# Transposing the decayed keys of linear attention on VectorE, in squares of 32, instead of on TensorE

### What does this kernel compute?

```python
def step(s, inp):
    qc, kc, vc, gc = inp
    b = jnp.cumsum(gc, axis=1)
    o_inter = jnp.einsum('bchd,bhde->bche', qc * jnp.exp(b), s)
    diff = b[:, :, None] - b[:, None, :]
    decay = jnp.exp(jnp.where(causal[None, :, :, None, None], diff, -jnp.inf))
    a = jnp.einsum('bijhd,bjhd->bhij', qc[:, :, None] * decay, kc)
    o_intra = jnp.einsum('bhij,bjhe->bihe', a, vc)
    b_last = b[:, -1]
    s_new = jnp.exp(b_last)[..., None] * s + jnp.einsum('bchd,bche->bhde', kc * jnp.exp(b_last[:, None] - b), vc)
    return s_new, o_inter + o_intra
```

### What was edited?

VectorE transposes the decayed keys straight into `khn`, in 16 instructions of 32 partitions and 256 elements each: instruction (z, g) takes the squares of 32 by 32 from partitions 32z of `dq`, columns 32g of every token tile, and writes them to partitions 32g of `khn`, columns 32z. They follow the key product on VectorE. TensorE's six transposes per head and ScalarE's copy from PSUM to `khn` are gone, and the counts of the semaphores are one smaller per head. GpSimd's overwriting of `dq[:, 0]` waits for VectorE's transposes instead of TensorE's.

```diff
@@ GpSimd, diffs
-                    free = 8 * q + (SLOT_FREE[i] if l else i - 1)
-                    if free:
-                        pool.wait_ge(lv_mm, free)
+                    free = SLOT_FREE[i] if l else i - 1
+                    if free == 1:
+                        pool.wait_ge(kh_ready, q + 1)
+                    elif 7 * q + free > 1:
+                        pool.wait_ge(lv_mm, 7 * q + max(free - 1, 0))
@@ ScalarE, gla_head
-                act.wait_ge(lv_mm, 8 * q + 1)
-                nc.scalar.copy(khn[:], PS[:, 6:8, :]).then_inc(kh_ready, 1)
@@ VectorE, gla_head
                 nc.vector.tensor_tensor(dq[:, 0, :, :], dq[:, 0, :, :], kk, ALU.mult).then_inc(lv_prod, 1)
+                dve.wait_ge(lv_prod, c + 1)
+                if q:
+                    dve.wait_ge(ot_done, q)
+                for z in range(P // 32):
+                    for g in range(P // 32):
+                        ins = nc.vector.transpose(khn[32 * g:32 * g + 32].rearrange("p d (b i) -> p d b i", i=P)[:, :, :, 32 * z:32 * z + 32],
+                                                  dq[32 * z:32 * z + 32, 0].rearrange("p d (b i) -> p d b i", i=P)[:, :, :, 32 * g:32 * g + 32])
+                ins.then_inc(kh_ready, 1)
 
                 def keep(i):
 
-                    dve.wait_ge(lv_mm, 8 * q + i + 1)
+                    dve.wait_ge(lv_mm, 7 * q + i)
@@ TensorE, gla_head
-                def hats():
-
-                    pe.wait_ge(lv_prod, c + 1)
-                    if q:
-                        pe.wait_ge(yg_f, 2 * q)
-                    for d, blocks in ((0, (0, 2, 3)), (1, (1, 2, 3))):
-                        for b in blocks:
-                            ins = nc.tensor.transpose(PS[:, 6 + d, b * P:(b + 1) * P], dq[:, 0, d, b * P:(b + 1) * P], ident[:])
-                    ins.then_inc(lv_mm, 1)
-
                 def level(i):
                     pe.wait_ge(lv_prod, c + i + 1)
                     if i > 3:
                         pe.wait_ge(lv_acc, 7 * q + i - 3)
-                    elif i > 1:
-                        pe.wait_ge(kh_ready, q + 1)
+                    elif i > 1 and q:
+                        pe.wait_ge(yg_f, 2 * q)
                     elif q:
                         pe.wait_ge(lv_acc, 7 * q)
...
-                    unit_rows(n, 0, [nothing, keys, lv[1], lv[2]])
+                    unit_rows(n, 0, [nothing, diagonal, lv[1], lv[2]])
                     at = {5: lv[3], 10: fourth, 16: lv[5], 22: lv[6], 28: lv[7]}
                 else:
-                    unit_rows(n, 0, [nothing, nothing, keys, nothing])
+                    unit_rows(n, 0, [nothing, nothing, diagonal, nothing])
                     at = {2: levels(1, 2), 10: third, 18: levels(5, 6), 26: lv[7]}
```

More of the change, by code:

```diff
@@ L1117, in gla_head @@
                     level_exp(7)
-                act.wait_ge(lv_mm, 8 * q + (4 if l else 7))
+                act.wait_ge(lv_mm, 7 * q + (3 if l else 6))
                 nc.scalar.activation(dq[:, 0, :, 0:T], b2[:, :, 0:T], ACT.Exp, scale=1.0 / TEMP).then_inc(lv_exp, 1)
@@ L2530, in updates @@
                     ins.then_inc(u_done, 1)
-                def keys():
-                    diagonal()
-                    hats()
                 def levels(*some):
```

### Where does the old version spend its time?

The page is one execution under the profiler, slowest core; times in us unless marked ns, Lnnn a source line. Parts: engine busy times, 40 slices in busy tenths (PEclk is TensorE's granted clock), DMA queues, the critical chain, the costliest instruction groups (busy, mean ns, idle before and its releaser), DMA issues.

```text
span 2210.8 us, 29923 instructions
## 1 busy us (share of the span) xinstructions
PE 2194.7 (99%) x12317; PEld 1914.9 (87%) x12317; DVE 1391.8 (63%) x1924; ACT 919.2 (42%) x1388; POOL 209.3 (9%) x313
## 2 busy tenths in 40 slices
PE   8999999999999999999999999999999999999999
PEld 7888888888888888888888898888889899999997
DVE  6988822677666565586762277665237868677754
ACT  4322212567644454332222153222126766555442
POOL 0000000000432340000000000000000034330000
PEclk9999999999999999999999999999999999999999
DMA  9776522221212222355543236565332243346864
GB/s 327 213 234 189 182 95 96 78 77 41 94 59 78 84 68 79 112 172 171 174 150 110 98 111 196 179 185 170 109 97 82 64 130 115 115 133 188 243 186 157
DMA packets 300385, 300.86 MB, mean 136 GB/s; under 512 B 9648, under 2 KB 267288, under 8 KB 300248
## 3 DMA queue, kind: packets, MB, share of 16 engines
q1 hardware_dynamic: 299648, 298.69, 43.6%
q10 hardware_dynamic: 600, 0.25, 0.0%
HBM read 297.86 MB, written 1.05 MB: 135 GB/s over the span
## 4 chain that ended last, share of the span: by engine, by line
PE 91%; DVE 4%; ACT 2%; DMA 1%; issue 1%; POOL 0%; SPq 0%; ACTq 0%; DVEq 0%
PE PS L1952 14%; PE PS L1953 14%; PE PS L1958 14%; PE PS L1938 6%; PE PS L1940 6%; PE PS L1939 6%; PE PS L1972 5%; PE PS L1977 5%; PE PS L1973 5%; PE PS L2518 2%; PE PS L2595 1%; PE PS L2096 1%; PE PS L2092 1%; PE PS L2091 1%; PE PS L2052 1%; PE PS L2529 1%
## 5 line engine op out<-in xcount | busy, mean ns | idle before, releaser
L1216 DVE TENSOR_TENSOR WL<-raw,WH 128x1024 fp32r<-128x1024 f32 x392 | 474.3, 1247 | 335.1 <-ACT WH L737 334.8
L737 ACT CAST WH<-raw 128x1024 fp32r<-128x1024 f32 x392 | 392.2, 1047 | 370.0 <-PE PS L1940 259.5
L1952 PE MATMUL PS<-hH,WH 128*128 128x512 f32 (+1 forms) x1536 | 541.3, 363 | 0.6 <-DVE sg L1486 0.6
L1953 PE MATMUL PS<-hL,WH 128*128 128x512 f32 (+1 forms) x1536 | 538.1, 360 | 0.0
L1958 PE MATMUL PS<-hH,WL 128*128 128x512 f32 (+1 forms) x1536 | 335.0, 360 | 0.0
L1952 PEld LDWEIGHTS PS<-hH,WH 128*128 128x128 f32 x1536 | 290.1, 189 | 44.8 <-DVE sg L1486 1.0
L1953 PEld LDWEIGHTS PS<-hL,WH 128*128 128x128 f32 x1536 | 290.1, 189 | 43.7 <-issue 0.7
L1958 PEld LDWEIGHTS PS<-hH,WL 128*128 128x128 f32 x1536 | 263.9, 189 | 43.7
L1244 DVE SCALAR_TENSOR_TENSOR mraw<-mraw,cst 128x1024 f32<-128x1024 f32 x196 | 242.2, 1278 | 17.4 <-DMA mraw<-in_w_mod 15.3
L1938 PE MATMUL PS<-hidH,WH 128*128 128x512 f32 (+1 forms) x576 | 214.4, 372 | 0.0
L1939 PE MATMUL PS<-hidL,WH 128*128 128x512 f32 (+1 forms) x576 | 213.9, 371 | 0.0
(11 more groups left out here) (290 smaller groups left out, 3559.0 us busy)
## 6 DMA issues: line engine op xcount, KB each, us to landing
raw<-in_ffn_w SPq DMA_DIRECT2D x176, 512.0 KB, 5.2
mraw<-in_w_mod SPq DMA_DIRECT2D x132, 512.0 KB, 4.7
raw<-in_w_in SPq DMA_DIRECT2D x52, 1024.0 KB, 5.3
raw<-in_ffn_w SPq DMA_DIRECT2D x44, 1024.0 KB, 4.9
raw<-in_w_branch_attn SPq DMA_DIRECT2D x8, 1024.0 KB, 5.1
raw<-in_w_branch_gla SPq DMA_DIRECT2D x8, 1024.0 KB, 5.1
raw<-in_w_out SPq DMA_DIRECT2D x8, 1024.0 KB, 5.1
mfirst_b<-in_w_mod SPq DMA_DIRECT2D x8, 512.0 KB, 11.8
```

The costliest lines, as they stand in the source:

```text
L737: nc.scalar.copy(half(WH, n % 2, e, rows), half(raw, n % 2, e, rows)).then_inc(hi_ready, 1)
L1216: nc.vector.tensor_tensor(half(WL, n % 2, e, rows), half(raw, n % 2, e, rows), half(WH, n % 2, e, rows).bitcast(F32), ALU.subtract).then_i ...
L1952: mm(o, wh[:, kt, cols], rh[:, kt, 0:T], start=kt == 0, stop=False)
L1953: mm(o, wh[:, kt, cols], rl[:, kt, 0:T], start=False, stop=False)
```

### How long did it take before?

| quantity | value |
|---|---|
| time, median of 3 runs | 2213.15 us (2212.89 to 2213.57) |
| time of the profiled execution | 2212.61 us |
| its span | 2210.8 us |
| TensorE matmul busy | 2194.7 us, 99% |
| VectorE busy | 1391.8 us, 63% |
| ScalarE busy | 919.2 us, 42% |
| GpSimd busy | 209.3 us, 9% |
| share of the chain that ended last | TensorE 91%, VectorE 4%, ScalarE 2% |

### Faster or slower?

Change in run time: +2.1%.

| | before | after |
|---|---|---|
| time, median | 2213.15 us (2212.89 to 2213.78, 5 runs) | 2260.37 us (2259.16 to 2261.83, 5 runs) |
| ratio | | 1.0214, 95% interval 1.0204 to 1.0225 |
| span of the profiled execution | 2210.8 us | 2257.7 us |
| TensorE busy, idle (span less busy) | 2194.7, 16.1 us | 2206.7, 51.0 us |
| VectorE busy | 1391.8 us | 1445.6 us |

The change costs 47 us, 2.1%. In the two spans the difference is 46.9 us: 34.9 us more of idle time on TensorE and, although 48 transposes are gone, 12.0 us more of busy time.

The account below looks back on a forecast made before the run. TensorE, busy for 99% of the span, was taken to bound the kernel. The sum was 2213.15 - 7.5 (work and waits removed) + 24 (new waits) = 2229.65 us; predicted 2229 us, range 2217 to 2241.

Parts of the forecast that it names:

- The main cause: VectorE, between key product and first level product: sixteen in-order transposes per head, 5.3 us, make TensorE wait 3.4 us in head 1.
- 24 us of new waits: TensorE before level products: about 14 us over four heads of block 0, 10 us over four of block 1.
- the 0.8 us removed: TensorE's earlier wait at its own 48 transposes, 0.8 us, claimed to go away with them.
- the price of one transpose: VectorE, 256 elements in each of 32 partitions: about 0.33 us each, 5.3 us for a head's sixteen.
- The gain: TensorE without its 48 transposes: 6.7 us of its time and 0.8 us of waiting saved, 7.5 us.
- The other side: VectorE transposes of only 0.15 us, 2.4 us fitting before the first level, about 2208 us; faster by over 0.2%: chance 0.09.

### Why was the prediction right and wrong?

**The main cause, forecast.** The forecast said that the time is lost because the transposes stand between the key product and the first level product on VectorE, which works in order, while TensorE, busy for 99% of the span, comes for that level shortly afterwards. That holds. TensorE waits 36.2 us in the changed kernel for level products and a weight split that stand behind the transposes, up to 6.15 us in one head. With one instruction of 1.25 us instead of 16 in 7.18 us the kernel took 2211.04 us against 2260.37 us, and with four in 2.87 us it took 2222.58 us. Both of these move the same elements but leave squares of 32 in the wrong place, so they show what the length costs and are no way to do the change.

**How the miss adds up.** The forecast was a loss of 16.5 us; in the two spans it is 46.9 us, 30.4 us more. Of these, 11.7 us are idle time on TensorE (34.9 us more than before, where the forecast had 24 us of new waits less the 0.8 us removed), 15.8 us are busy time at the slow clock, forecast at nothing, and 2.9 us are busy time that the removed transposes did not give back. With only the waits put right the sum would have been about 2242 us, still 18.5 us short.

**Step that failed first: the price of one transpose.** The forecast took 0.33 us for 256 elements, worked out from a 1024-element product and a scan of 128, 5.3 us for a head. One takes 0.436 us, and the next starts 0.45 us after it, 7.2 us for a head. Three sizes measured (256, 512 and 1024 elements in 436, 706 and 1245 ns) lie on one line of 1.05 ns for an element and 0.17 us for each instruction. As they ran on 32, 64 and 128 lanes, they don't separate lanes from elements. Other instructions of the changed kernel do (groups by line, VectorE):

```profile
L1669 DVE TENSOR_TENSOR gw<-gw_raw,gw 32x1024 fp32r<-32x1024 f32 x2 | 2.4, 1218 | 0.1
L1719 DVE TENSOR_TENSOR dq<-dq,b 128x1024 f32<-128x1024 f32 x8 | 9.8, 1226 | 17.1 <-ACT b L1052 17.1
```

An operation on two tensors of 1024 elements takes 1.22 us on 32 lanes and 1.23 us on 128. Sixteen instructions of 32 lanes therefore move four times the elements per lane, and pay the fixed part 16 times, 2.7 us of the 7.2 us. The rows of before had shown a fixed part: the forecast put 256 elements at less than the 0.40 us that the scan took for 128, and a straight line through that scan and the product (1.22 us for 1024) gives 0.52 us for 256, which is an estimate. The Trainium skill, "VectorE: DVE Perf Modes", section "The TRN2 errata", puts the fp32 addition of two tensors at (N + 151)/0.96 ns; an estimate from it for these three sizes is 424, 691 and 1224 ns. It says this of another operation; the transposes measured lie within 3% of it. The waits were forecast as 14 us for block 0 and 10 us for block 1, and measured 21.2 and 15.0 us. The missing 1.9 us in each of seven heads is 13 us, close to the 12 us of that miss.

**Step that was missing: the clock.** The sum let TensorE come out of each wait at full speed. In the first wait it idled from 590.4 us, its granted clock was at half by 594 us, and the matmuls behind it ran at 1.2 GHz until about 599 us. The changed kernel and the one with a single wide transpose execute the same TensorE instructions, in 2206.7 and 2190.9 us of busy time: 15.8 us from the clock. It is a consequence of the waits, and most of it overlaps with a wait that would otherwise come: with TensorE kept busy by transposes of no use in six of the waits, its clock stayed full behind them, but it then waited about 1.0 us at the second level in each head of block 0, and the kernel took 2255.56 us, only 4.8 us less.

**A path that was not priced: the buffer.** The forecast priced the order on VectorE. In block 0 the transposes also hold the buffer into which GpSimd writes the differences of the next level; these, their exponential and their product take about 6.3 us after the last transpose (594.5 to 600.8 us), and TensorE takes the second level right then, at 601.17 us. With the transposes moved behind the first level product, the first level did not wait at all, the second waited 7.21 us, and the kernel took 2270.84 us. So moving them by one level product gives nothing back; no run put them later.

**The gain.** The 7.5 us taken from TensorE (6.7 us of transposes, 0.8 us of waits) were counted in full. Even with the one wide transpose only 2.2 us of them arrived, at an interval that reaches to no difference. Two things are missing. TensorE waited 3.4 us for level products there, 1.0 us of it at the second level of the first head. And the six transposes of a head cost less than their 0.82 us, because records of matmuls overlap: the next matmul starts 0.57 us after the first of them. From the diagonal product to the first level, in head 1 of block 0, TensorE took 4.42 us before and 3.77 us with the wide transpose:

```profile
646.51 1.06 PE L2495 MATMUL PS<-gkq 128*128 128x128 f32 x8
...
646.80 1.06 PE L2500 MATMUL PS<-gkq 128*128 128x128 f32 x8
...
650.57 1.06 PE L2513 MATMUL PS<-dq 128*128 128x128 f32 x8
```

The first line is of the kernel before, where the first level starts at 650.93 us; the others are of the kernel with the wide transpose. That is 0.65 us for a head, 5.2 us for eight (an estimate); in all, TensorE's busy time fell by 3.8 us.

**The other side.** The way to a faster kernel was named as transposes of 0.15 us each, 2.4 us for a head, giving about 2208 us. With blocks of 1.25 and 2.87 us the times were 2211.04 and 2222.58 us. An estimate on the line between them puts 2.4 us at about 2219 us, above the kernel before: the condition was false, and its time was too low.

### What carries over to other kernels?

Work moved off the busiest engine is no gain if its new place stands in front of what that engine waits for; read the room between producer and consumer before, here 1.9 us in a head (key product done at 647.0 us, a level product of 1.2 us behind it, TensorE there at 650.1 us), and compare it with the length of what is put in. An instruction on 32 of 128 lanes costs as much as one on all of them (1.22 and 1.23 us for 1024 elements), so count elements per lane and instructions, not bytes. And follow the buffers as well as the queue: freeing one level of the queue alone made the kernel 10.5 us slower. That a reordering which frees both would help is not shown.

### What did the runs show of the hardware?

- VectorE's transposes of 32-bit squares take 0.17 us for each instruction and 1.05 ns for an element of the free dimension, on one line for 32 x 256, 64 x 512 and 128 x 1024. That lanes add nothing is seen on operations on two tensors, 1.218 us on 32 lanes and 1.226 us on 128 for 1024 elements.
- Within a run of the 32-lane transposes each starts only after the one before has ended (16 in 7.18 us, 0.449 us apart at 0.436 us each), while scans of 0.40 us start 0.32 us apart. It is not the transpose alone that does this: behind the wide one, which ended at 588.30 us, the level product started at 588.23 us. In the run each instruction also writes to other partitions than the one before; no run separates the causes.
- Waits of 3.4 to 6.2 us on TensorE were followed by stretches at 1.2 GHz, in which eight small matmuls took up to 2.08 us instead of 1.06 us. With the four transposes of 64 lanes the clock stayed at 2.4 GHz in block 0, where TensorE waited 1.82 us at most and ran on between, but in block 1 it fell to 1.2 GHz behind waits of 0.75 and 1.45 us. So the length of a single wait does not settle it.
- TensorE transposes whose result nobody reads made the kernel 4.8 us faster: they kept the clock up in time that was lost anyway.
